# The loop over spilled expert blocks between the 25th and 26th step of a mixture-of-experts stage

**Trace summary.** The page is one execution under the profiler, slowest core; times in us unless marked ns, Lnnn a source line. Parts: engine busy times, 40 slices in busy tenths (PEclk is TensorE's granted clock), DMA queues, the critical chain, the costliest instruction groups (busy, mean ns, idle before and its releaser), DMA issues.

```text
span 1558.4 us, 17178 instructions
## 1 busy us (share of the span) xinstructions
PE 1348.8 (87%) x6271; PEld 684.8 (44%) x6271; DVE 626.3 (40%) x1396; ACT 403.1 (26%) x886; POOL 82.5 (5%) x113
## 2 busy tenths in 40 slices
PE   2899999999997889988899936999998899898750
PEld 2654444464664445444455523444443344343320
DVE  5716446410344766666333353322232223222206
ACT  3233311113666555555133310000000000000005
POOL 0000000010003000000000000000000000000004
PEclk8899999999997999999999966999999999999985
DMA  9712245220004860000542363999999999999929
GB/s 338 154 41 70 93 162 182 88 109 0 1 1 119 244 236 1 1 1 1 215 163 84 109 239 123 366 400 412 395 402 401 408 403 399 408 401 410 403 101 301
DMA packets 109451, 326.68 MB, mean 210 GB/s; under 512 B 26796, under 2 KB 51000, under 8 KB 100792
## 3 DMA queue, kind: packets, MB, share of 16 engines
q1 hardware_dynamic: 96296, 295.67, 50.6%
q0 software_dynamic: 6288, 18.90, 3.8%
q10 hardware_dynamic: 6784, 11.02, 1.9%
HBM read 285.69 MB, written 42.49 MB: 211 GB/s over the span
## 4 chain that ended last, share of the span: by engine, by line
PE 31%; SPq 13%; DMA 6%; DVE 5%; issue 3%; ACT 2%; POOL 1%; ACTq 0%; DVEq 0%; POOLq 0%
SPq L645 11%; PE ps L1435 7%; PE ps L1475 5%; PE ps L1486 5%; DMA arena<-expert_w 5%; PE ps L1525 4%; PE ps L1341 2%; PE ps L1358 2%; PE ps L1378 2%; SPq L643 1%; ACT arena L1024 1%; POOL arena L833 1%; SPq L692 1%; PE ps L1465 1%; PE ps L1420 1%
## 5 line engine op out<-in xcount | busy, mean ns | idle before, releaser
L1198 PE MATMUL ps<-arena 128*128 128x512 f32 x512 | 222.0, 593 | 0.0
L1486 PE MATMUL ps<-arena 128*32 128x256 f32 (+1 forms) x1408 | 196.2, 497 | 24.9 <-DMA arena<-expert_w 22.6
L1525 PE MATMUL ps<-arena 128*32 128x256 f32 (+2 forms) x832 | 152.7, 498 | 4.3 <-DMA arena<-expert_w 2.0
L1198 PEld LDWEIGHTS ps<-arena 128*128 128x128 f32 x512 | 96.6, 190 | 117.8 <-issue 117.7
L1205 PE MATMUL ps<-arena 128*128 128x512 f32 (+1 forms) x384 | 142.9, 530 | 1.2 <-ACT arena L866 1.2
L1486 PEld LDWEIGHTS ps<-arena 128*32 128x32 f32 (+1 forms) x1408 | 73.5, 126 | 133.5 <-issue 116.4
L1475 PE MATMUL ps<-arena 128*128 128x512 f32 x256 | 116.6, 614 | 9.2 <-DVE arena L2029 9.1
L1435 PE MATMUL ps<-arena 128*128 128x512 f32 x256 | 112.7, 592 | 0.1
L1024 ACT ACTIVATE arena<-arena 128x640 f32<-128x640 f32 (+7 forms) x128 | 92.8, 726 | 59.2 <-DVE arena L1831 59.2
L1205 PEld LDWEIGHTS ps<-arena 128*128 128x128 f32 x384 | 71.8, 189 | 65.6 <-issue 58.7
L1358 PE MATMUL ps<-arena 128*128 128x128 f32 x528 | 79.9, 285 | 21.2 <-ACT arena L1024 9.2
(11 more groups left out here) (319 smaller groups left out, 1325.8 us busy)
## 6 DMA issues: line engine op xcount, KB each, us to landing
arena<-expert_w SPq DMA_DIRECT2D x99, 2048.0 KB, 33.7
arena<-ada_w SPq DMA_DIRECT2D x12, 2048.0 KB, 9.2
d_y<-arena SPq DMA_DIRECT2D x24, 512.0 KB, 6.9
arena<-x SPq DMA_DIRECT2D x16, 512.0 KB, 4.5
arena<-w_in SPq DMA_DIRECT2D x4, 2048.0 KB, 9.7
d_y<-arena ACTq DMA_DIRECT2D x40, 128.0 KB, 8.3
arena<-w_out SPq DMA_DIRECT2D x2, 2048.0 KB, 14.6
out<-arena SPq DMA_DIRECT2D x8, 512.0 KB, 2.7
```

The source lines that it names most:

```text
L1198: last = nc.tensor.matmul(b, w(k), hT[:, k, 512 * c:512 * c + 512], start=(k == 0), stop=(k == KT - 1))
L1486: last = nc.tensor.matmul(ps[width * j:width * j + width, 2 if width == 64 else 3, 0:span], xgT[s][:, k, lo:lo + width], w_up[slots[n]][:, ...
L1525: last = nc.tensor.matmul(dst, hid_T[s][:, at_:at_ + width], w_down[slot][:, k, span * j:span * j + span], start=(k == 0), stop=(k == 3))
```

**Starting point.**

- time, median of 3 runs (lowest to highest): 1560.51 us (1558.95 to 1562.81)
- profiled execution: time, span: 1560.6 us, 1558.4 us
- mean granted TensorE clock: 0.936
- TensorE matmul busy: 1348.8 us, 87% of the span
- VectorE busy: 626.3 us, 40%
- ScalarE busy: 403.1 us, 26%
- expert weight loads: 99 of 2 MB, median 33.7 us from issue to landing

**Computes.**

```python
def grouped_expert_ffn(hf, eidx, gate, w1, w3, w2):
    ...                                  # sort the 2048 (token, expert) pairs by expert
    def run_block(args):                 # one block of up to 128 rows of one expert
        toks, gts, ei = args
        xb = hf[toks]
        hb = jax.nn.silu(xb @ w1[ei]) * (xb @ w3[ei])
        return (hb @ w2[ei]) * gts[:, None]

    ys = lax.map(run_block, (row_tok.reshape(-1, R), row_gate.reshape(-1, R), block_e))
    return jax.ops.segment_sum(ys.reshape(P, D), row_tok, num_segments=T)
```

**Change tried.** The loop over spilled blocks moves from behind step 31 to between step 24 and step 25. Step 24's down product and store now run within step 24. The loop gets its own semaphores; its three weights become uses (1, OVER), (3, OVER), (2, OVER) of the ring, and the loads that follow in their slots wait for `over_end`. The block uses the row, hidden and result buffers of step 24's parity (`so`). TensorE and GpSimd wait for `over_end`, which VectorE raises after its loop; before its loop VectorE waits for the store of step 24. ScalarE waits in each block for its store to land.

```diff
+OVER_AT, OVER = 24, NE
 def weight_uses():
     uses = []
     for q in range(NE):
-        uses += [(1, q), (3, q)] + [(2, q - 1)] * (q > 0)
+        uses += [(1, q), (3, q)] + [(2, q - 1)] * (q > 0 and q != OVER_AT + 1)
+        if q == OVER_AT:
+            uses += [(2, q)] + [(n, OVER) for n in (1, 3, 2)]
     return uses + [(2, NE - 1)]
...
             def slot_free(use):
                 n, q = use
-                if n == 1:
+                if q == OVER:
+                    sp.wait_ge(over_end, 1)
+                elif n == 1:
                     sp.wait_ge(up_half, q + 1)
...
             for v in range(NS - 1, len(LOADS)):
                 n, q = LOADS[v]
+                if q == OVER and n == 1:
+                    for j in range(3):
+                        slot_free(USES[v + j - NS])
+                    sp_blocks = sp.value_load(block_tab[0:1, 28:29], min_val=NE, max_val=NB)
+                    with sp.Fori(0, (NB - NE) // 2) as i:
+                        with sp.If(2 * i + NE < sp_blocks):
+                            load_over(i, 0)
+                            with sp.If(2 * i + NE + 1 < sp_blocks):
+                                load_over(i, 1)
+                if q == OVER:
+                    continue
...
             for q in range(NE):
                 gather_rows(q)
+                if q == OVER_AT + 1:
+                    pool.wait_ge(xg_turned, OVER_AT + 1)
+                    ...
+                    pool.wait_ge(over_end, 1)
...
+            def over_block(i, s):                      # ScalarE
+                b = 2 * i + s
+                act.wait_ge(over_up_half, b + 2)
+                nc.scalar.activation(act1[so], ps[:, 2, :], ACT.Silu).then_inc(over_silu, 1)
+                act.wait_ge(over_yo, b + 2)
+                act.sem_inc(idx_seen, 1)
+                to = d_y[bass.ds(P * (b + NE), P), :]
+                for n in range(2):
+                    act.dma_start(to[64 * n:64 * n + 64, :], yo[so][64 * n:64 * n + 64, :]).then_inc(over_stored, 16)
+                act.wait_ge(over_stored, 32 * b + 32)
+                act.sem_inc(over_yo_free, 1)
...
             for q in range(NE):                        # TensorE
                 static_up(q)
                 if q + 1 < NE:
                     f_turn(q + 1, (q + 1) % 2, STEP_ROWS[q + 1], (q + 1) // 2 + 1)
-                if q:
+                if q and q != OVER_AT + 1:
                     static_down(q - 1)
                 f_turn_hidden(q, q % 2, STEP_ROWS[q])
+                if q == OVER_AT:
+                    static_down(q)
+                    pe.wait_ge(xgT_ready, OVER_AT + 2)
+                    pe.wait_ge(yo_ready, OVER_AT + 1)
+                    pe.wait_ge(table_ready, 1)
+                    e_blocks = pe.value_load(block_tab[0:1, 28:29], min_val=NE, max_val=NB)
+                    with pe.Fori(0, (NB - NE) // 2) as i:
+                        with pe.If(2 * i + NE < e_blocks):
+                            over_block(i, 0)
+                            with pe.If(2 * i + NE + 1 < e_blocks):
+                                over_block(i, 1)
+                    pe.wait_ge(over_end, 1)
             static_down(NE - 1)
...
                 hidden_turned(q, q % 2, STEP_ROWS[q], q < 2)      # VectorE
+                if q == OVER_AT:
+                    static_result(q)
+                    dve.wait_ge(y_stored[so], STORES[OVER_AT + 2])
+                    v_blocks = dve.value_load(block_tab[0:1, 28:29], min_val=NE, max_val=NB)
+                    with dve.Fori(0, (NB - NE) // 2) as i:
+                        ...
+                    dve.drain().then_inc(over_end, 1)
+                if q == OVER_AT + 1:
+                    dve.wait_ge(over_landed, 1)
             static_result(NE - 1)
-            (the loop stood here, on every engine behind step 31)
```

More of the change, by code:

```diff
@@ L100 @@
     SLOT_OF[u] = v if v < NS else SLOT_OF[USES[v - NS]]
-    fills[SLOT_OF[u]] += 1
+    fills[SLOT_OF[u]] += u[1] != OVER
     FILLS[u] = 16 * fills[SLOT_OF[u]]
-OVER_SLOT = [[SLOT_OF[USES[len(LOADS) - NS + 3 * s + j]] for j in range(3)] for s in range(2)]
-OVER_FILLS = [[16 * fills[j] for j in slots] for slots in OVER_SLOT]
+OVER_SLOT = [SLOT_OF[(n, OVER)] for n in (1, 3, 2)]
 STORES = [0, 0]
@@ L403, in build @@
         out_turned, outs_read = sem("out_turned"), sem("outs_read")
-        wout_scaled, pool_e, router_in, xt_in = sem("wout_scaled"), sem("pool_e"), sem("router_in"), [sem(f"xt_in{i}") for i in range(2)]
+        wout_scaled, pool_e, router_in = sem("wout_scaled"), sem("pool_e"), sem("router_in")
         diag_ready = sem("diag_ready")
@@ L421, in build @@
         stage_f, y_zeroed = sem("stage_f"), sem("y_zeroed")
-        idx_seen, store_seen = sem("idx_seen"), sem("store_seen")
+        idx_seen = sem("idx_seen")
+        over_w_in = [sem(f"over_w_in{j}") for j in range(3)]
+        over_xg_in, over_silu, over_hid, over_hid_turned, over_hidT, over_stored = (
+            sem("over_" + n) for n in ("xg_in", "silu", "hid", "hid_turned", "hidT", "stored"))
+        over_free = [sem("over_" + n) for n in ("turned", "xgT", "up_half", "up", "down", "yo", "yo_free")]
+        over_turned, over_xgT, over_up_half, over_up, over_down, over_yo, over_yo_free = over_free
+        over_end, over_landed = sem("over_end"), sem("over_landed")
+        so = OVER_AT % 2
         y_in = [sem(f"y_in{i}") for i in range(NT)]
@@ L662, in _ @@
             for t in range(2):
-                sp.dma_start(xt[t], d["x"][t * P:(t + 1) * P, :]).then_inc(xt_in[t], 16)
+                sp.dma_start(xt[t], d["x"][t * P:(t + 1) * P, :]).then_inc(x_in[t], 16)
             for v in range(5):
@@ L673, in _ @@
                     sp.wait_ge(x2_stored[t % 2], 16 * (t // 2) + 16)
-                    sp.dma_start(xt[t % 2], d["x"][(t + 2) * P:(t + 3) * P, :]).then_inc(xt_in[t % 2], 16)
+                    sp.dma_start(xt[t % 2], d["x"][(t + 2) * P:(t + 3) * P, :]).then_inc(x_in[t + 2], 16)
                 if t == NT - 2:
@@ L688, in _, with load_over @@
             sp.wait_ge(table_ready, 1)
+            def load_over(i, s):
+                b = 2 * i + s
+                e = sp.value_load(block_tab[0:1, bass.ds(b, 1)], min_val=0, max_val=NE - 1)
+                for n, free, j in ((1, over_up_half, 0), (3, over_up, 1), (2, over_down, 2)):
+                    sp.wait_ge(free, b + 1)
+                    sp.sem_inc(idx_seen, 1)
+                    src = d[f"expert_w{n}"][bass.ds(e, 1)]
+                    if n == 2:
+                        sp.dma_start(w_down[OVER_SLOT[j]], src.rearrange("a (k p) n -> p (a k) n", p=P)).then_inc(over_w_in[j], 16)
+                    else:
+                        sp.dma_start(w_up[OVER_SLOT[j]], src.rearrange("a (p k) n -> p (a k) n", p=P)).then_inc(over_w_in[j], 16)
             for v in range(NS - 1, len(LOADS)):
                 n, q = LOADS[v]
+                if q == OVER and n == 1:
[9 more added lines that the diff above has]
+                    continue
                 place = ORDER[q]
@@ L695, in _ @@
                 load_weight(SLOT_OF[LOADS[v]], n, e)
[L697 to L715, removed]
             sp.wait_ge(up_done, NE)
@@ L806, in gather_rows @@
                                         bounds_check=S - 1, oob_is_err=False).then_inc(xg_in[q % 2], 16)
-            for q in range(NE):
-                gather_rows(q)
             def gather_over(i, s):
-                pool.wait_ge(xg_turned, 2 * i + NE - 1 + s)
+                pool.wait_ge(over_turned, 2 * i + s + 1)
                 nc.gpsimd.tensor_copy(idx_col[s], row_tok[:, bass.ds(2 * i + NE + s, 1)]).then_inc(idx_ready[s], 1)
@@ L816, in gather_over @@
                 pool.sem_inc(idx_seen, 1)
-                pool.indirect_dma_start(xg[s], None, d_xn,
+                pool.indirect_dma_start(xg[so], None, d_xn,
                                         bass.IndirectOffsetOnAxis(ap=idx_col[s], axis=0),
[L819 to L827, removed]
+                                        bounds_check=S - 1, oob_is_err=False).then_inc(over_xg_in, 16)
+            for free in over_free:
+                pool.sem_inc(free, 1)
+            for q in range(NE):
+                gather_rows(q)
+                if q == OVER_AT + 1:
+                    pool.wait_ge(xg_turned, OVER_AT + 1)
+                    pool.wait_ge(table_ready, 1)
+                    p_blocks = pool.value_load(block_tab[0:1, 28:29], min_val=NE, max_val=NB)
+                    with pool.Fori(0, (NB - NE) // 2) as i:
+                        with pool.If(2 * i + NE < p_blocks):
+                            gather_over(i, 0)
+                            with pool.If(2 * i + NE + 1 < p_blocks):
+                                gather_over(i, 1)
+                    pool.wait_ge(over_end, 1)
             pool.drain().then_inc(stage_f, 1)
@@ L1109, in store @@
                                .then_inc(y_stored[s], 16)
+            def over_block(i, s):
+                b = 2 * i + s
```

(88 more changed lines are left out.)

**Outcome.** New time over old: 1.0037, so close to no change.

The changed kernel takes 1565.86 us (median of 16 runs, 1560.84 to 1568.44); the kernel before, measured beside it, 1560.16 us. The ratio is 1.0037 with a 95% interval of 1.0025 to 1.0048: about 5.7 us slower. Besides the move, the whole change joins a few semaphores of earlier stages, which the shortened diff leaves out; up to step 23 the two traces stay within 0.5 us of each other (step 23's gated rows are turned at 1335.46 us before and 1334.96 after).

The account below looks back on a forecast made before the run. Weight stream bounds the stage before, TensorE after. Block terms from 1360 sum to 1402 for step 25; plus 104 gives static end 1506 beside 1505.3 before, so no change: 1561 us, range 1552 to 1571.

Parts of the forecast that it names:

- the 0.3% that it called most likely: Whole kernel: time within 0.3% of the kernel before, chance 0.38, against faster 0.30 and slower 0.32.
- The block stays serial, the weight bytes stay, only idle time can be saved.: Spilled block, moved ahead of step 25: still serial, same weight bytes; only idle TensorE time can be saved.
- VectorE must wait for step 24's store, 8.3 us plus issue.: Before the block's scaling: VectorE waits for step 24's store to land, 8.3 us plus issue, since the block borrows that buffer.
- the sum said 1370: Start of the block's scaling: step 24's down product ends near 1360, then 10 us for result copy and store wait.
- 15.7 us of up and 7.2 us of down products.: Moved block on TensorE: up products take 15.7 us and the down product 7.2 us.
- 3 us for drain, empty passes and release.: Behind the block's result copy: a guessed 3 us for drain, empty loop passes and the release of TensorE before step 25.
- 104 us from there to the end of static work.: Step 25's start to static work's end: 113.6 us before, less 3.65 us of product and some 7 us of weight waits.
- the term of about 1 us for the missing down product: From step 25 on: about 1 us added because step 24's down product no longer hides the gate's latency there.
- The ring fills while the block runs, and TensorE, not the stream, sets the end.: From step 25 on: the ring filled during the block removes some 7 us of weight waits; TensorE sets the end, 1506.
- The last store and the gathers stay as they are.: End of the stage: the last store and the gathers after it were taken as unchanged.
- The strongest way to a slower end: branches, loop exits and a late landing, together 9 us, 1570.: Five engines' branches and loop exits, code fetched through a full DMA queue, late store: 9 us more, 1570; slower chance 0.32.

**Why the prediction was right in its mechanism and low by 5 us.**

The main cause of the measured outcome: the moved block stays serial on TensorE, and from step 25 on TensorE, not the weight stream, sets the time, so that new stops of TensorE count against the time. In the two profiled executions, from the turn of step 24's gated rows to the last result copy of the stage, TensorE's waits grew by 9.1 us. About 8.5 us of waits for weights went, and so did 1.5 us without a named cause and the 6.34 us in which the block had waited for its rows at the old place. In their place came a stop of 12.15 us for the store of step 24, one of 6.66 us behind the block for empty loop passes, and 6.7 us in five smaller ones. Matmuls that ran at the lower granted clock added 6.0 us more than before. The end of the stage moved by 11.0 us and not by the sum, mostly because step 24 came 3.2 us earlier in this execution, which the change does not explain; and the gap before the final gathers shrank by 5.3 us.

With the store's wait moved to the copy that needs it the kernel took 1556.96 us, 8.9 us less; with the loops cut from 12 passes to one, 1559.31 us, 6.6 us less; with both, 1551.08 us. With the block's ring units given back earlier, so that the weight stream did not run dry, it took 1565.69 us: no change.

The forecast was no change, 1561 us in a range of 1552 to 1571; measured were 1565.86 us, 0.37% above the kernel before: inside the range, but slower by more than the noise, and just outside the 0.3% that it called most likely. Two errors of opposite sign cancelled by half, and that part is luck. Point by point:

- *The block stays serial, the weight bytes stay, only idle time can be saved.* Right. Matmul busy time is 1348.8 us before and 1350.3 us after.
- *VectorE must wait for step 24's store, 8.3 us plus issue.* Right in kind, too small: of the store's two halves one landed after 6.3 us, the other after 11.12 us, and 1.3 us of loop set-up followed. Why the second took so long is not shown: the DMA engines ran full (1.02 mean busy share, about 425 GB/s), but so they did for most of the stage, and the 40 stores of this line took 2.3 to 13.0 us. The median of a row of the profile is a poor price for the one store that is waited for. By luck it did not show in the sum, because step 24's down product ended at 1356.4 and not at 1360: the rows were scaled from 1370.1 us, and the sum said 1370.
- *15.7 us of up and 7.2 us of down products.* Too small by 1.4 and 1.6 us: they took 17.09 and 8.83 us, at mean granted clocks of 0.82 and 0.81. The sum took durations over from the old place. The length of the stop ahead of them does not explain the difference: with that stop cut to 2.73 us they still took 16.91 and 8.83 us, and behind one of 13.19 us, with the ring units given back earlier, 15.68 and 7.13 us. What sets it stays open.
- *3 us for drain, empty passes and release.* It was 5.4 us (copy ends 1402.27, step 25 starts 1407.66). Together with the products this makes step 25 start at 1407.7 and not at 1402.
- *104 us from there to the end of static work.* It took 108.2 us (1407.66 to 1515.82). In the kernel before, the waits for weights in that stretch were 3.97 and 2.00 us, not 7; the 2.58 us ahead of step 25 lie in front of it. With them went 2.3 us of slow clock at step 29 and a wait of 1.5 us, so more fell away than the sum said. But the term of about 1 us for the missing down product was far too small: without it between them, step 25 waited 0.9 us for its gate and step 26 2.1 us for its scaled rows, and at the lower granted clock their up products took 13.39 and 15.72 us where 10.69 and 14.01 us are the times at the full one. No run tests this part by itself.
- *The ring fills while the block runs, and TensorE, not the stream, sets the end.* Right: from step 25 on TensorE waits for no weight.
- *The last store and the gathers stay as they are.* Wrong, and the step that hid half of the error: it put the empty passes at the old place at nothing. The static work ended 9.8 us later than forecast (1515.8 against 1506), yet the time was only 4.9 us above the forecast, because at the old place ScalarE's empty passes had run on behind the last store and held up the first gather. With the loops cut to one pass, the kernel before shows the gap from the last copy to the first gather at 4.4 in place of 9.3 us.
- *The strongest way to a slower end: branches, loop exits and a late landing, together 9 us, 1570.* Right in kind: the store's flight and the loop exits are the two stops that the runs price, at 8.9 and 6.6 us; part of both was in the sum already. That code fetched through a full DMA queue cost anything, no run shows.

**What to carry to other kernels.**

Before moving a serial block to where a stream seems to set the time, ask whether TensorE has idle time there at all: work that is moved, not overlapped, can gain no more than the idle time it fills, and pays for every hand-over at both of its ends. A wait belongs at the instruction that needs it: one wait for a store, placed at the head of a block and not at the copy that writes the buffer, cost 8.9 us here. A product that is pulled out from between two steps may have been hiding the latency of the engines around it. And a loop with a run-time bound is not free when it is empty: its passes cost where somebody waits behind them, so count them at the old place as well as at the new one.

**What the runs showed of the hardware.**

A pass of the loop that only tests and goes on took 0.55 us on VectorE. In the changed kernel the chain of waits behind the block shows the loop (line 2152) coming round, from about 1401.4 to 1407.5 us for the 11 empty passes, for example

```profile
1401.96 0.07 DVEq L2152
1402.52 0.07 DVEq L2152
```

The first passes run while the result copy is still busy (1401.04 to 1402.27 us), so only 5.3 of these 6.1 us showed as TensorE's stop. On ScalarE, in the kernel before, a pass took about 0.59 us. The Trainium skill ("Advanced Engine Details and Errata", Control Flow Timing) gives about 108 ns for a compare-and-branch and 51 ns for a branch. Two of the first and one of the second would make 0.27 us a pass, an estimate from that page; the runs show twice that, and the measurement decides.

A stop of TensorE can be paid again behind it. The windows view of the changed kernel (stretch: length, busy us and count of each engine, granted clock, DMA share, GB/s), across the wait, the up products behind it, the stop behind the block and step 25's up products:

```profile
1357.20:1373.00 15.80, 2.18 (x9) 1.79 (x10) 2.64 (x8) 0.00 (x0) 0.00 (x0) 0.54 1.02 425
1373.00:1390.00 17.00, 16.88 (x32) 6.89 (x32) 0.02 (x1) 0.60 (x1) 0.00 (x0) 0.82 1.00 419
...
1402.30:1407.60 5.30, 0.00 (x0) 0.00 (x0) 0.00 (x0) 0.00 (x0) 0.00 (x0) 0.88 0.38 99
1407.60:1421.00 13.40, 13.34 (x97) 4.84 (x97) 0.00 (x0) 0.00 (x0) 1.95 (x2) 0.79 0.92 322
```

Over the stretch with the longer stop the granted clock was 0.54, near the lower of TensorE's two levels (1.2 and 2.4 GHz). The Trainium skill ("TensorE: Matmul & The Clock Gate", What's actually happening) says that the array's clock is gated to half when the array has been idle; in this stretch the trace agrees. Over the shorter stop itself the mean was still 0.88, and it was 0.79 over step 25's products behind it.

One profiled execution of each kernel shows how far the price follows the length of the stop (us):

| kernel | stop, then the block's up products | stop, then step 25's up products |
|---|---|---|
| changed | 12.15, 17.09 | 6.66, 13.39 |
| store's wait moved | 2.73, 16.91 | 6.66, 13.29 |
| one pass | 12.48, 16.04 | 1.36, 10.69 |
| ring units given back earlier | 13.19, 15.68 | 6.66, 13.52 |
| wait moved and one pass | 2.74, 16.78 | 1.36, 10.69 |
| the same products where the granted clock was 1.00 | 14.00 | 10.69 |

Behind the block, the stop of 6.66 us cost step 25's products 2.6 to 2.8 us, and the one of 1.36 us nothing. Ahead of the block, the products lost 1.7 to 3.1 us in every execution, and not more behind the longer stops. There TensorE had also stopped for 2.1 to 2.3 us ahead of the short turn of the block's rows.
